# Sliding-window attention: the transposes of a block's probabilities go ahead of the previous block's product with the values

## The chip, the cores and the metric

The kernel runs on one core of a Trainium2 chip. The metric is the time of one execution on the device in microseconds (us), the median of several runs. TensorE is called PE here, VectorE DVE, ScalarE ACT, GpSimd POOL and the queue that issues DMAs SP, as the profile does.

## What is computed

A small decoder trunk over one sequence of 1024 tokens with 1024 features, float32: a gated mixer and a gated feed-forward network with a causal convolution (layer A), then shared keys and values, sliding-window attention and a second feed-forward network (layer B). The change touches the attention alone:

```python
q = rms_norm(rms_norm(x) @ w_q)          # 16 heads of 64, blocks of 128 tokens
logits = q @ k_band.T * HEAD_DIM ** -0.5  # each block sees its own keys and the previous block's
logits = where(mask, logits + bias, -inf)
m = maximum(max(logits), sink)
p = exp(logits - m)
p = p / (sum(p) + exp(sink - m))
o = p @ v_band
return o @ w_o
```

There are 4 groups of heads (4 query heads that share one key and value head) and 8 blocks of 128 tokens, so 32 blocks (group, n).

## The kernel before

Every engine runs its own list of instructions in order, and the lists meet in semaphores. Products in float32 precision are made of three matmuls on operands split into a high and a low part (`three`, L1849 to L1851): ACT copies the high part (`..._hi`), DVE or POOL subtracts to get the low part (`..._lo`).

The attention loops over groups (function `core(j, first)` on each engine; group 0 stands alone as `first`, groups 1 to 3 are a loop), and in each over blocks n. One block goes through the engines like this:

- PE, `q_transpose`: four transposes of the queries into bank 6; ACT copies them (`q_copy`). PE, `logits` (L2148, L2149): eight matmuls of 256 columns into banks 0 and 1.
- DVE (L1763): adds the bias to the logits, writes them to `lg` (two buffers, by n % 2) and takes their maximum; L1770 and L1771 form the exponent's offset. ACT (L1149, L1151): the exponentials and their sums. DVE (L1777, L1778): the reciprocal of the denominator. POOL, `probabilities` (L655): multiplies, semaphore `p_done`.
- PE, `p_transpose(m)` (L2172): transposes the probabilities of block m into banks 2 and 3, eight transposes (four for m = 0, which has no previous block), semaphore `pT_full`. ACT, `p_upper` (L1106): `pT_hi`. DVE, `p_lower` (L1713): `pT_lo`, which reads banks 2 and 3 once more, semaphore `pT_ready`.
- PE, `weighted(m)`: the product with the values, six matmuls of 512 columns (three for m = 0) from `pT_hi` and `pT_lo` into bank 7, semaphore `o_full`. ACT, `o_upper` (L1113): `o_hi`. DVE, `o_lower` (L1721): `o_lo`, semaphore `o_ready`.

`pT_hi`, `pT_lo`, banks 2 and 3, and bank 7 exist once, for one block at a time.

The blocks overlap by the order written out in each list. In step n, PE does `q_transpose(n+1)`; in the groups behind the first, and in the last two steps of the first, one or two output steps (`step_out`, twelve matmuls for two: the product of the previous group's `o_hi`, `o_lo` with `w_o`, added to `xT` by DVE at L1312); `logits(n+1)`; then `weighted(n-2)` and `p_transpose(n-1)`. In step n, DVE does the logits of n, `p_lower(n-2)`, the additions of the output steps, the denominator of n, and `o_lower(n-2)`. ACT does `p_upper(n-2)`, `q_copy(n+1)`, the exponentials of n, and `o_upper(n-2)`. The output steps of block 2 and block 6 wait for `o_ready`, since they begin on another half of the tokens. Block 7 of a group and the transposes of block 7 fall into the start of the next group, before its first step; that part, and the tail behind the last group, stand in lines of their own.

Counts of semaphores are kept by `blk`: `pe.wait_ge(pT_ready, blk.now(-1))` in step n waits until block n-2's `pT_lo` is done.

Of the kernel before, what the change touches and what calls it, by code (L numbers as in the profile page):

```python
# [10 lines left out]
NCH = T // P  # L11
# [129 lines left out]
def build(nc, x_t, w_av, w_au, w_ao, w_f_in, w_f_out, w_kv, w_q, w_o, w_s, b_s, params, c_dram, x_dram, out_t):  # L141
    ctx = ExitStack()
    with ctx:
        def sem(name):
            return ctx.enter_context(nc.semaphore(name))
# [200 lines left out]
        pT_ready = sem("pT_ready")  # L346
# [1472 lines left out]
        def _(pe):  # L1819
# [27 lines left out]
            def three(out, w_h, w_l, m_h, m_l, start, stop, **kw):  # L1847

                nc.tensor.matmul(out, w_h, m_h, start=start, stop=False, **kw)  # L1849
                nc.tensor.matmul(out, w_h, m_l, start=False, stop=False, **kw)  # L1850
                return nc.tensor.matmul(out, w_l, m_h, start=False, stop=stop, **kw)  # L1851
# [279 lines left out]
            blk, grp = Count(), Count()  # L2131

            def q_transpose(off):
                pe.wait_ge(q2_ready, blk.now(off))
                for h in range(QPK):
                    mm = nc.tensor.transpose(banks[:, 6, h * P:(h + 1) * P],
                                             q2[:, h, :, :].rearrange("p a d -> p (a d)").bitcast(F32),
                                             ident[:, :])
                mm.then_inc(qT_full, 1)

            def logits(n, off):
                pe.wait_ge(qT_done, blk.now(off))
                if n:
                    pe.wait_ge(lg_done, blk.now(off - 1))
                k0 = max(n - 1, 0) * P
                for h in range(QPK):
                    to = banks[:, h // 2, h % 2 * 256:(h % 2 + 1) * 256]
                    nc.tensor.matmul(to, qT[:, h, :], kT_hi[:, k0:k0 + 256], start=True, stop=False)  # L2148
                    mm = nc.tensor.matmul(to, qT[:, h, :], kT_lo[:, k0:k0 + 256], start=False, stop=True)  # L2149
                mm.then_inc(lg_full, 1)  # L2150

            def weighted(m, wait_o):

                pe.wait_ge(pT_ready, blk.now(-1))
                if wait_o:
                    pe.wait_ge(o_ready, blk.now(-2))
                if m in (0, 4):
                    pe.wait_ge(vd_ready, grp.now() * 2 - (1 if m == 0 else 0))
                keys = (1,) if m == 0 else (0, 1)
                for b in keys:  # L2160
                    v = m - 1 + b
                    mm = three(banks[:, 7, :], vd_hi[:, v, :, :].rearrange("p a d -> p (a d)"),
                               vd_lo[:, v, :, :].rearrange("p a d -> p (a d)"),
                               pT_hi[:, b, :], pT_lo[:, b, :], b == keys[0], b == 1)
                mm.then_inc(o_full, 1)

            def p_transpose(m):

                pe.wait_ge(p_done, blk.now())
                for b in ((1,) if m == 0 else (0, 1)):  # L2170
                    for h in range(QPK):
                        mm = nc.tensor.transpose(banks[:, 2 + b, h * P:(h + 1) * P],  # L2172
                                                 lg[:, m % 2, h, b, :], ident[:, :])
                mm.then_inc(pT_full, 1)
# [4 lines left out]
            def step_out(n, which):  # L2179
                half, dt = step_outs(n)[which]  # L2180
                if which == 0:
                    if n == 0 or n == 6:
                        slot = 1 if n == 0 else 0
                        pe.wait_ge(w_ready[slot], use[slot].add())
                    if n == 6:
                        pe.wait_ge(o_ready, blk.now(-2))
                    if n == 2:
                        pe.wait_ge(o_ready, blk.now(-2))
                attn_out(half, dt)

            def core(j, first):
                if not first:
                    step_out(0, 0)
                    pe.wait_ge(lg_done, blk.now())
                pe.wait_ge(kdup_done, grp.add())
                for n in range(NCH):
                    mm = nc.tensor.transpose(banks[:, n // 4, n % 4 * P:(n % 4 + 1) * P],
                                             kdup[:, n, :, :].rearrange("p a d -> p (a d)"), ident[:, :])
                mm.then_inc(kT_full, 1)
                if first:  # L2200
                    pe.wait_ge(cols_free[1], cols[1].now())
                q_transpose(1)
                if not first:
                    weighted(6, True)
                    p_transpose(7)
                pe.wait_ge(kT_ready, grp.now())
                logits(0, 1)
                for n in range(NCH):
                    if n + 1 < NCH:
                        q_transpose(2)  # L2210
                    if (n and not first) or n >= 6:
                        step_out(n, 0)
                    if not first or n >= 6:
                        step_out(n, 1)
                    if n + 1 < NCH:
                        logits(n + 1, 2)
                    if n >= 2 or (n == 1 and not first):
                        weighted((n - 2) % NCH, not first or n > 2)
                    if n:
                        p_transpose(n - 1)  # L2220
                    blk.add()

            core(0, True)
            loop(1, NKV - 1, [(use[0], 1), (use[1], 1), (blk, NCH), (grp, 1), (outs[0], NCH), (outs[1], NCH)],
                 lambda j: core(j, False))
            step_out(0, 0)
            weighted(6, True)
# [76 lines left out]
```

## Time and profile before

| | us |
|---|---|
| median of 3 runs | 2156.25 (2155.83 to 2158.32) |
| profiled execution | 2151.52 |
| its span, first to last instruction | 2149.7 |
| PE busy (matmuls) | 2019.0, 94% |
| DVE busy | 1391.1, 65% |
| ACT busy | 907.1, 42% |
| POOL busy | 444.9, 21% |

The attention blocks lie between about 1190 and 1445 us of the span. Each line of a timeline gives the start in us from the span's start, the duration in us, engine, line, operation, what it writes and reads, and in brackets how long the engine had been idle and which instruction released it. A `x8` merges eight neighbours of a kind. The granted clock (PEclk) is a share of the full 2.4 GHz.

### The profile page before, as it was taken

How to read it: one execution, taken by the hardware profiler on the slowest of the kernel's cores; microseconds unless marked ns; L12 is line 12 of the kernel's file. 1: busy time of each engine (PE TensorE's matmuls, PEld its weight loads, DVE VectorE, ACT ScalarE, POOL GpSimd, SP SyncE). 2: the span in 40 equal slices, each digit the busy share in tenths (PEclk: the TensorE clock that was granted, in tenths of full speed). 3: DMA queues.
4: the chain of work that ended last, by engine and by line, in shares of the span. 5: the costliest groups of instructions: out<-in, count | busy, mean ns of one | idle time of the engine just before them, and what ended most of it. 6: DMA issues, size and time to landing. Idle time of an engine off the chain costs nothing.

```text
span 2149.7 us, 29145 instructions
## 1 busy us (share of the span) xinstructions
PE 2019.0 (94%) x9972; PEld 1703.1 (79%) x9972; DVE 1391.1 (65%) x2035; ACT 907.1 (42%) x1533; POOL 444.9 (21%) x315
## 2 busy tenths in 40 slices
PE   5999699899999999999799698879899999999999
PEld 4988578788888888888799577767688888888887
DVE  5345557878888773443543577779888788863433
ACT  4233334544444433343311567764544444443332
POOL 3000001233333300000520344422233333300000
PEclk9999899999999999999899899999999999999999
DMA  3111043122222145333011000012122122254433
GB/s 141 40 50 49 20 156 118 41 78 97 78 78 91 65 171 210 144 143 113 30 51 59 20 1 20 20 59 79 59 79 88 68 98 78 88 207 164 175 144 121
DMA packets 44719, 192.95 MB, mean 90 GB/s; under 512 B 4336, under 2 KB 4464, under 8 KB 32368
## 3 DMA queue, kind: packets, MB, share of 16 engines
q1 hardware_dynamic: 44656, 192.12, 24.6%
q8 instruction: 38, 0.62, 0.1%
q14 instruction: 25, 0.20, 0.0%
HBM read 156.45 MB, written 35.65 MB: 89 GB/s over the span
## 4 chain that ended last, share of the span: by engine, by line
PE 81%; DVE 12%; issue 3%; ACT 3%; POOL 1%; DVEq 0%; ACTq 0%; POOLq 0%
PE banks L1849 27%; PE banks L1851 26%; PE banks L1850 26%; DVE lg L1763 2%; DVE t_lo L1429 1%; DVE pT_lo L1713 1%; DVE t_sum L1616 1%; DVE t_sum L1419 1%; DVE o_lo L1721 1%; ACT o_hi L1113 1%; POOL nrm L559 1%; DVE small L1770 0%; DVE fw_lo L1411 0%; DVE xT L1518 0%; PE banks L1936 0%
## 5 line engine op out<-in xcount | busy, mean ns | idle before, releaser
L1849 PE MATMUL banks<-t_hi,fw_hi 128*128 128x512 f32 x1952 | 763.3, 391 | 18.6 <-DVE fw_lo L1472 17.0
L1851 PE MATMUL banks<-t_hi,fw_lo 128*128 128x512 f32 x1952 | 760.9, 390 | 0.0
L1850 PE MATMUL banks<-t_lo,fw_hi 128*128 128x512 f32 x1920 | 748.7, 390 | 0.0
L1849 PEld LDWEIGHTS banks<-t_hi,fw_hi 128*128 128x128 f32 x1952 | 367.6, 188 | 99.5 <-DVE fw_lo L1472 17.7
L1851 PEld LDWEIGHTS banks<-t_hi,fw_lo 128*128 128x128 f32 x1952 | 367.5, 188 | 76.7
L1850 PEld LDWEIGHTS banks<-t_lo,fw_hi 128*128 128x128 f32 x1920 | 361.5, 188 | 75.1 <-issue 0.5
L1567 DVE TENSOR_TENSOR fw_lo<-raw,fw_hi 128x512 fp32r<-128x512 f32 x176 | 121.7, 693 | 267.1 <-ACT fw_hi L960 267.0
L960 ACT ACTIVATE fw_hi<-raw 128x512 fp32r<-128x512 f32 x176 | 110.9, 631 | 299.7 <-PE banks L1851 299.7
L578 POOL TENSOR_TENSOR nrm<-raw 128x512 f32<-128x512 f32 x40 | 53.7, 1344 | 748.8 <-DVE fw_lo L1472 437.6
L916 ACT ACTIVATE xT<-xT,par 128x1024 f32<-128x1024 f32 x88 | 109.3, 1245 | 161.5 <-DVE xT L1498 118.2
L1511 DVE SCALAR_TENSOR_TENSOR xT<-xT,par 128x1023 f32<-128x1023 f32 x88 | 151.4, 1721 | 0.0
L1219 DVE TENSOR_TENSOR w_lo<-w_raw,w_hi 128x1024 fp32r<-128x1024 f32 x45 | 58.9, 1309 | 139.3 <-ACT w_hi L695 80.1
L1472 DVE TENSOR_TENSOR fw_lo<-raw,fw_hi 128x512 fp32r<-128x512 f32 x120 | 122.0, 1017 | 24.4 <-ACT fw_hi L890 24.4
L890 ACT ACTIVATE fw_hi<-nrm 128x512 fp32r<-128x512 f32 x160 | 99.9, 625 | 68.2 <-PE banks L1851 68.2
L1472 DVE TENSOR_TENSOR fw_lo<-nrm,fw_hi 128x512 fp32r<-128x512 f32 x160 | 110.0, 688 | 23.6 <-ACT fw_hi L890 20.2
L1849 PE MATMUL banks<-w_hi,h_hi_b 128*128 128x256 f32 x384 | 112.6, 293 | 7.6 <-DVE h_lo_b L1274 4.0
L1849 PE MATMUL banks<-h_hi_a,w_hi 128*128 128x512 f32 x256 | 102.0, 398 | 18.2 <-DVE w_lo L1219 18.2
L1518 DVE SCALAR_TENSOR_TENSOR xT<-xT,par 128x1022 f32<-128x1022 f32 x88 | 116.0, 1318 | 0.3
L1850 PE MATMUL banks<-w_lo,h_hi_b 128*128 128x256 f32 x384 | 110.9, 289 | 0.0
L1851 PE MATMUL banks<-w_hi,h_lo_b 128*128 128x256 f32 x384 | 110.9, 289 | 0.0
L584 POOL TENSOR_TENSOR nrm<-nrm,raw 128x512 f32<-128x512 f32 x40 | 86.9, 2174 | 86.6 <-DVE fw_lo L1472 86.6
L1850 PE MATMUL banks<-h_lo_a,w_hi 128*128 128x512 f32 x256 | 101.0, 395 | 0.0
(169 smaller groups left out, 3282.0 us busy)
## 6 DMA issues: line engine op xcount, KB each, us to landing
raw<-in_w_f_in SPq DMA_DIRECT2D x44, 1024.0 KB, 4.8
raw<-in_w_f_out SPq DMA_DIRECT2D x44, 1024.0 KB, 4.8
c_scratch<-xT SPq DMA_DIRECT2D x44, 512.0 KB, 2.6
c_raw<-c_scratch SPq DMA_DIRECT2D x44, 512.0 KB, 5.6
w_raw<-in_w_ao SPq DMA_DIRECT2D x16, 512.0 KB, 3.3
x_scratch<-xT SPq DMA_DIRECT2D x4, 2048.0 KB, 7.2
xT<-x_scratch SPq DMA_DIRECT2D x4, 2048.0 KB, 13.4
xT<-in_x_t SPq DMA_DIRECT2D x16, 256.0 KB, 6.7
```

What stands on the lines that cost most here:

```text
L584: nc.gpsimd.tensor_tensor(w_sum(3), w_sum(1), a12, ALU.add).then_inc(sums_done, 1)
L890: nc.scalar.activation(fw_hi[n % RING_F], weight(q, source), ACT.Copy).then_inc(fw_hi_done, 1)
L916: nc.scalar.activation(y_row(q, r), z_row(q, r), ACT.Identity, bias=par[:, bass.ds(tile + (conv + 6 * FT), 1)], scale=par[:, bass.ds(tile ...
L960: nc.scalar.activation(fw_hi[u], raw[g % 2][:, u, :], ACT.Copy).then_inc(fw_hi_done, 1)
L1219: nc.vector.tensor_tensor(w_lo[:, slot, :], w_raw[:, slot, :], w_hi[:, slot, :].bitcast(F32), ALU.subtract).then_inc(w_ready[slot], 1)
L1472: nc.vector.tensor_tensor(fw_lo[n % RING_F], weight(q, PRODUCTS[p][0]), fw_hi[n % RING_F].bitcast(F32), ALU.subtract).then_inc(fw_ready, 1)
L1511: link(nc.vector.scalar_tensor_tensor(out=y[:, 1:T], in0=z[:, 0:T - 1], scalar=par[:, bass.ds(i * 2 + (q * FT + r + conv + 2 * FT), 1)], i ...
L1518: nc.vector.scalar_tensor_tensor(out=y[:, 2:T], in0=z[:, 0:T - 2], scalar=par[:, bass.ds(i * 2 + (q * FT + r + conv), 1)], in1=y[:, 2:T], ...
L1567: nc.vector.tensor_tensor(fw_lo[u], raw[g % 2][:, u, :], fw_hi[u].bitcast(F32), ALU.subtract).then_inc(fw_ready, 1)
L1849: nc.tensor.matmul(out, w_h, m_h, start=start, stop=False, **kw)
L1850: nc.tensor.matmul(out, w_h, m_l, start=False, stop=False, **kw)
L1851: return nc.tensor.matmul(out, w_l, m_h, start=False, stop=stop, **kw)
```

## The change

In each step n of `core` on PE, `p_transpose(n-1)` is issued ahead of `weighted(n-2)`. Because the transposes write banks 2 and 3, from which DVE makes `pT_lo` of block n-2, PE now waits for `pT_ready` of block n-2 before them; `weighted` has kept its own wait for the same value. This applies to steps 2 to 7 of every group and to step 1 of the groups behind the first (there the product is block 7's of the group before, and the transposes are block 0's). The starts of the groups, where `weighted(6)` stands before `p_transpose(7)`, and the tail behind the last group are as before. ACT, DVE, POOL and SP are unchanged.

```diff
--- before.py
+++ after.py
@@ -2214,10 +2214,13 @@
                         step_out(n, 1)
                     if n + 1 < NCH:
                         logits(n + 1, 2)
-                    if n >= 2 or (n == 1 and not first):
-                        weighted((n - 2) % NCH, not first or n > 2)
+                    old = n >= 2 or (n == 1 and not first)
+                    if old:
+                        pe.wait_ge(pT_ready, blk.now(-1))
                     if n:
                         p_transpose(n - 1)
+                    if old:
+                        weighted((n - 2) % NCH, not first or n > 2)
                     blk.add()
 
             core(0, True)
```

## Rows read from the trace of the kernel before

**Rows 1.** the page, busy time of each engine, its share of the span, instructions.

```profile
PE 2019.0 (94%) x9972; PEld 1703.1 (79%) x9972; DVE 1391.1 (65%) x2035; ACT 907.1 (42%) x1533; POOL 444.9 (21%) x315
```

**Rows 2.** windows of the attention: busy time by engine, granted clock (PEclk), DMA.

```profile
1200.00:1240.00 40.00, 27.70 (x147) 23.72 (x148) 25.86 (x88) 26.30 (x79) 17.57 (x14) 0.86 0.04 14
...
1240.00:1320.00 80.00, 70.83 (x408) 59.18 (x407) 63.01 (x198) 56.05 (x154) 34.39 (x27) 1.00 0.04 14
```

**Rows 3.** waits, 1190 to 1460 us: who waits for whom, total, times, longest.

```profile
DVE o_lo L1721 <- ACT o_hi L1113: 31.7, 28, 2.2
...
ACT o_hi L1113 <- PE banks L1851: 29.6, 31, 4.8
...
PE banks L1849 <- DVE pT_lo L1713: 19.5, 17, 2.2
...
DVE pT_lo L1713 <- ACT pT_hi L1106: 5.5, 4, 1.6
...
ACT pT_hi L1106 <- PE banks L2172: 0.6, 1, 0.6
```

**Rows 4.** timeline, a steady block; start, duration, instruction, [idle before, releaser].

```profile
1335.05 1.22 DVE L1713 TENSOR_TENSOR pT_lo<-banks,pT_hi 128x1024 fp32r<-128x1024 f32 x1
...
1336.32 0.50 PE L1849 MATMUL banks<-pT_hi,vd_hi 128*128 128x512 f32 x1
...
1337.81 1.03 PE L2172 MATMUL banks<-ident,lg 128*128 128x128 f32 x8
...
1338.01 0.77 ACT L1113 ACTIVATE o_hi<-banks 64x256 fp32r<-64x256 f32 x2 [0.67 <-PE banks L1851]
...
1338.81 0.86 DVE L1721 TENSOR_TENSOR o_lo<-banks,o_hi 64x256 fp32r<-64x256 f32 x2 [1.06 <-ACT o_hi L1113]
...
1339.81 0.48 DVE L1763 CUSTOM_DVE_ANT_0 lg<-banks,bias_j,small 128x256 f32<-128x256 f32 x1
...
1341.55 0.17 DVE L1770 TENSOR_SCALAR small<-small 128x4 f32<-128x4 f32 x1
...
1341.83 1.22 DVE L1713 TENSOR_TENSOR pT_lo<-banks,pT_hi 128x1024 fp32r<-128x1024 f32 x1
```

**Rows 5.** timeline of POOL, the same block's probabilities.

```profile
1331.47 1.90 POOL L655 TENSOR_TENSOR lg<-lg,small 128x1024 f32<-128x1024 f32 x1 [2.93 <-DVE small L1778]
```

**Rows 6.** timeline of PE and DVE, blocks 6 and 7.

```profile
1354.50 0.47 PE L1849 MATMUL banks<-o_hi,w_hi 128*128 128x512 f32 x1 [0.49 <-issue]
...
1356.56 1.22 DVE L1713 TENSOR_TENSOR pT_lo<-banks,pT_hi 128x1024 fp32r<-128x1024 f32 x1
...
1358.29 0.40 PE L1849 MATMUL banks<-pT_hi,vd_hi 128*128 128x512 f32 x1
...
1359.68 1.03 PE L2172 MATMUL banks<-ident,lg 128*128 128x128 f32 x8
...
1360.47 0.48 PE L1849 MATMUL banks<-o_hi,w_hi 128*128 128x512 f32 x1
...
1365.61 0.50 PE L1849 MATMUL banks<-pT_hi,vd_hi 128*128 128x512 f32 x1 [2.16 <-DVE pT_lo L1713]
```

**Rows 7.** PE at the lower clock: timeline, and the window of five us.

```profile
1209.79 1.74 PE L2172 MATMUL banks<-ident,lg 128*128 128x128 f32 x8
...
1426.04 0.62 PE L1849 MATMUL banks<-pT_hi,vd_hi 128*128 128x512 f32 x1 [2.17 <-DVE pT_lo L1713]
...
1428.59 1.57 PE L2172 MATMUL banks<-ident,lg 128*128 128x128 f32 x8
...
1429.92 0.48 PE L1849 MATMUL banks<-o_hi,w_hi 128*128 128x512 f32 x1
...
1425.00:1430.00 5.00, 3.96 (x15) 3.26 (x15) 2.80 (x6) 2.81 (x11) 1.90 (x1) 0.66 0.57 210
```

**Rows 8.** timeline of PE, four transposes of a group's first block.

```profile
1324.60 0.60 PE L2172 MATMUL banks<-ident,lg 128*128 128x128 f32 x4
...
1325.03 0.60 PE L2136 MATMUL banks<-ident,q 128*128 128x128 f32 x4
```

## The prediction, made before the changed kernel ran

> **What bounds the kernel now.** I read the page first: PE is busy 94% of the span [rows 1], so one is tempted to count PE's work alone. The change adds and removes no work on PE, so the question is what the attention stage waits for, and that is read from the stage. In the windows, PE is busy only 27.70 of 40 us in the first head group and 70.83 of 80 us behind it [rows 2]: it has holes of a tenth to a third there. The waits of the stretch name them [rows 3]: PE's first product waits for DVE's `pT_lo` 19.5 us in 17 times, ACT's `o_hi` waits for PE's products 29.6 us in 31 times, and DVE's `o_lo` waits for ACT's `o_hi` 31.7 us in 28 times. Three engines that wait for each other in a ring: the stage is bound by a loop of latencies, not by an engine.
>
> The timeline of one steady block lets the reader walk that loop [rows 4]. DVE starts `pT_lo` at 1335.05; PE starts the product at 1336.32 (1.27 later, 0.05 after `pT_lo` ends); six matmuls later ACT starts `o_hi` at 1338.01 (1.69); DVE starts `o_lo` at 1338.81 (0.80); being in order, DVE starts the next block's logits (L1763) only then, at 1339.81 (1.00); L1770 follows at 1341.55 (1.74) and the next `pT_lo` at 1341.83 (0.28). Sum 1.27 + 1.69 + 0.80 + 1.00 + 1.74 + 0.28 = 6.78 us, and the distance between the two `pT_lo` is 6.78 us: nothing else sets the block's pace. The transposes (L2172) start at 1337.81, behind the product, and nothing on the loop waits for them: they lie beside ACT's `o_hi` and DVE's `o_lo`.
>
> **The change, part by part.** (1) *Order.* In blocks n = 2..7 eight transposes, and in n = 1 of groups 1 to 3 four, go ahead of the six matmuls (three for block 0). No instruction is added but a wait; no DMA is issued by either step, so SP's queue isn't touched, and POOL's only link is `p_done`, below.
>
> (2) *The new wait.* PE must wait for `pT_ready` of block n-2 before the transposes, since they write the banks 2 and 3 that `pT_lo` still reads. So the transposes can't fill the hole ahead of the product: hole and wait stay where they were, and what follows is longer. Queued behind the waiting instruction are the transposes, the product, the next `q_transpose` and output steps; ACT's `p_upper` waits for the first, `o_upper` for the second. The product's own wait finds its value there already. What the extra wait instruction costs no row shows: at least nothing, at most the 0.05 us that PE took to react to `pT_lo` [rows 4], times 27 is 1.3 us. I take nothing, since the one reaction is only moved.
>
> (3) *The other wait that comes earlier*, `p_done` of block n-1: POOL multiplied block 2's probabilities from 1331.47 to 1333.37 [rows 5], for transposes at 1337.81 [rows 4]. It is over 3 us early at the new place too, so it costs nothing; if that cover went, POOL's 1.90 us would come into the loop.
>
> (4) *The product starts later.* From the first of eight transposes to a matmul of 512 columns behind them, as it will be, is 0.79 us (1359.68 to 1360.47 [rows 6]), and 1.33 in the slow case below (1428.59 to 1429.92 [rows 7]). The transposes' own duration by the row, 1.03 [rows 4], is the other end: it would hold if the product could not overlap their ends. I take 0.79, since the pair of rows has the same kinds in the same order. Four transposes: 1324.60 to 1325.03, 0.43 [rows 8]. All of this enters the loop, between `pT_lo` and `o_hi`: 6.78 + 0.79 = 7.57.
>
> Does a slack swallow it? DVE's idle 1.06 us ahead of `o_lo` [rows 4] is no slack: DVE sits there until `o_hi` ends, so a later `o_hi` moves `o_lo`, the logits and the next `pT_lo` one for one. PE was late in some blocks rather than waiting. In block 6 `pT_lo` started at 1356.56, so PE could have begun at 1357.83, and began at 1358.29 [rows 6]. But its lateness came from `o_lo` too, for which the output step of block 6 waited (until 1354.50 [rows 6]); block 2 is alike. The transposes still stand between that step and the product, so the whole 0.79 counts there as well. Block 7 has no logits and waits 2.16 us for `pT_lo` at 1365.61 [rows 6]; that wait grows by what is added.
>
> What is late next: PE. After the product come `q_transpose` and the output steps, which are no longer delayed by the transposes, so PE arrives at the next logits some 0.8 us earlier relative to the loop, and waits for `lg_done`, then again for `pT_lo`. PE's holes grow by 0.8 us a block, off the path.
>
> (5) *What comes earlier*: `pT_full` of block n-1, by the six matmuls, 1.49 us (1336.32 to 1337.81 [rows 4]). ACT takes `p_upper` only behind `o_upper` of n-2, and that now ends later; ACT waited for the transposes once, 0.6 us [rows 3]. Gain between nothing and 0.6; I take nothing.
>
> (6) *The clock.* PE's granted clock falls where PE stands idle: the product of block 7 in the last group, after 2.17 us of waiting, took 2.55 us (1426.04 to 1428.59) instead of 1.49 and its transposes 1.57 instead of 1.03, in a stretch of granted clock 0.66 [rows 7], that is in part at 1.2 GHz. One such stretch prolongs the new loop by (2.55 - 1.49) + (1.33 - 0.79) = 1.6 us. In the first group, whose mean clock is 0.86 [rows 2], two blocks of six ran their product or transposes slow (the first with transposes of 1.74 at 1209.79 [rows 7]); with the last group's that is three in 24. With longer holes there can be more: between none and about seven, up to 11 us. I take one, 1.6 us.
>
> The Trainium skill, TensorE: Matmul & The Clock Gate, Part 4: PE-mode transpose, says that transposes don't count as busy PE in the usual way and that the full clock doesn't engage for them. Here eight of them took 1.03 us in the fast block and 1.57 in the slow stretch, so the trace doesn't agree: they run at both levels. By the rule every block's transposes would cost the slow price and the sum would be some 11 us more (a rival below has this price).
>
> **Sum.** 21 blocks x 0.79 = 16.6; 3 slow ones x 1.33 = 4.0; 3 x 0.43 = 1.3; clock 1.6: 23.5, say 24 us. The profiled execution took 2151.52 us (span 2149.7); with the change 2175.5. The median of the runs is 2156.25, 4.7 above the profiled one; the same 24 us on it give 2180. Behind the attention every stage begins when the last output step is through, so the shift goes through to the end.
>
> **Rivals.** *Absorbed by PE's holes (5%).* If the loop isn't the bound and the order only shuffles idle time, the time stays 2156. For it: PE's total work is the same, and PE is near full (70.83 of 80). Against it: 6.78 = 6.78.
>
> *Faster: the probabilities are ready sooner (4%).* If ACT's `p_upper` and with it `pT_lo` were what ends last, an earlier `pT_full` would shorten blocks. The place is the group's start, where DVE waits for `pT_hi` 5.5 us in 4 times [rows 3]; all of it gone with the 0.6 of ACT gives 2156 - 6 = 2150. It decides only if the transposes end later than ACT is free from `o_upper`; but ACT waited for them once in 32, so the other waits for `pT_hi` have another cause on ACT.
>
> *The clock breaks down (10%).* PE's hole in the steady blocks grows from 0.3 to over 1 us of 7.6. If that is enough to lose the full clock there too, ten more slow stretches cost 16 us: 2156 + 22 + 16 = 2194. For it: three losses in the present trace. Against: the groups behind the first lose 9.2 of 80 us to holes as it is, at clock 1.00 [rows 2].
>
> *Transposes always slow when first (3%)*, behind a wait, whatever the cause: 24 x 1.33 [rows 7] + 1.3 + clock 1.1 = 34 us, 2190.
>
> **How the numbers follow.** 78% for the forecast, whose own spread is 2170 (a third of the blocks hide it after all: 24 x 2/3 x 0.79 + 1.3 = 14) to 2190 (the bounds of clock and wait together: 21.9 + 11 + 1.3 = 34). This is also the range; outside it lie the rivals with 2156, 2150 and 2194. A difference of 0.2%, about what a measurement of this kernel can tell from none, is 4 us: slower 91%, within 5%, faster 4%.
>
> **What would show it.** Right: in the steady block the `pT_lo` are 7.5 to 7.7 us apart; the transposes start 0.05 us after `pT_lo` ends; DVE's wait for `o_hi` rises from 1.06 to about 1.9 us a block, over 50 us in all; PE has two waits a block. Wrong: if the distance stays at 6.8 us with transposes ahead of the product, my loop isn't the bound; if it grows by far more than 0.9 at granted clock 1.00, the transposes wait for something that I judged early; if it shrinks, `p_upper` was the end of it. If the steady blocks fit and the total is off, the clock term is the mistake.

## The result and the profile after

The changed kernel takes 2188.57 us (median of 4 runs, 2180.64 to 2189.48) against 2156.78 for the kernel before: 1.0139 times, 95% interval 1.0114 to 1.0163, so 31.8 us by the medians (25 to 35 by the interval). That is the forecast direction and inside the range, about 8 us more than the 24 that were taken. The profiled execution took 2189.48 us, its span 2187.8; against the profiled execution before, one of the quicker ones, the span is 38.1 us longer.

The page's line for PE first, then the windows that answer to [rows 2] (busy us of PE, PEld, DVE, ACT, POOL; granted clock; DMA).

```profile
PE 2036.5 (93%) x9972; PEld 1715.3 (78%) x9972; DVE 1391.8 (64%) x2035; ACT 906.9 (41%) x1533; POOL 444.4 (20%) x315
```

```profile
1200.00:1240.00 40.00, 24.82 (x106) 21.86 (x107) 21.25 (x77) 22.66 (x70) 15.94 (x13) 0.63 0.04 14
1240.00:1320.00 80.00, 67.76 (x356) 55.39 (x355) 53.09 (x168) 46.37 (x132) 28.62 (x21) 0.94 0.02 8
```

As many matmuls as before, but PE is busy 17.5 us longer: the same instructions ran longer. The clock of the first window fell from 0.86 to 0.63. The second, which here takes in the end of the first group too, has 0.94 instead of 1.00. Since the blocks now lie later, a fair comparison cuts both traces at the same `pT_lo`: from the first of the first group to the seventh, and from there to the last of all. Before, then after:

```profile
1207.62:1249.80 42.18, 31.08 (x168) 25.86 (x169) 27.54 (x91) 29.05 (x83) 16.61 (x12) 0.92 0.04 13
1249.80:1437.97 188.17, 166.82 (x935) 139.04 (x936) 148.01 (x455) 127.92 (x355) 81.70 (x59) 0.99 0.05 17
```

```profile
1209.27:1263.62 54.35, 39.37 (x168) 32.99 (x169) 27.26 (x91) 29.04 (x83) 16.63 (x12) 0.72 0.03 10
1263.62:1474.26 210.64, 175.58 (x935) 144.03 (x936) 147.76 (x455) 127.73 (x355) 81.59 (x59) 0.95 0.05 15
```

The numbers of matmuls agree (168 and 935). The first group is 12.2 us longer, at a clock of 0.72 instead of 0.92; the rest is 22.5 us longer, at 0.95 instead of 0.99. PE is busy 17.1 of these 34.6 us; the other 17.6 are longer holes.

The waits that answer to [rows 3], over 1190 to 1490 us:

```profile
DVE o_lo L1721 <- ACT o_hi L1113: 67.5, 28, 4.3
ACT o_hi L1113 <- PE banks L1851: 65.6, 32, 4.8
...
PE banks L2172 <- DVE pT_lo L1713: 20.0, 18, 3.0
...
PE banks L2148 <- DVE small L1763: 19.6, 17, 3.3
```

PE's wait for `pT_lo` has only moved, from the product to the transposes (19.5 to 20.0). DVE's wait for `o_hi` has doubled. PE's second wait, for the logits' bank, comes 17 times rather than the 8 times of before:

```profile
PE banks L2148 <- DVE small L1763: 11.9, 8, 2.6
```

The timeline of a steady block, to be laid beside [rows 4]:

```profile
1289.72 1.22 DVE L1713 TENSOR_TENSOR pT_lo<-banks,pT_hi 128x1024 fp32r<-128x1024 f32 x1
...
1290.99 1.09 PE L2172 MATMUL banks<-ident,lg 128*128 128x128 f32 x8 [0.26 <-DVE pT_lo L1713]
...
1291.84 0.48 PE L1849 MATMUL banks<-pT_hi,vd_hi 128*128 128x512 f32 x1
...
1293.52 0.77 ACT L1113 ACTIVATE o_hi<-banks 64x256 fp32r<-64x256 f32 x2 [1.51 <-PE banks L1851]
...
1294.32 0.86 DVE L1721 TENSOR_TENSOR o_lo<-banks,o_hi 64x256 fp32r<-64x256 f32 x2 [1.90 <-ACT o_hi L1113]
...
1295.31 0.48 DVE L1763 CUSTOM_DVE_ANT_0 lg<-banks,bias_j,small 128x256 f32<-128x256 f32 x1
...
1297.16 0.35 PE L2148 MATMUL banks<-kT_hi,qT 128*128 128x256 f32 x1 [0.49 <-DVE small L1763]
...
1297.34 1.22 DVE L1713 TENSOR_TENSOR pT_lo<-banks,pT_hi 128x1024 fp32r<-128x1024 f32 x1
```

The two `pT_lo` are 7.62 us apart (6.78 before, 7.57 forecast). Every distance is the old one (1.27, then product to `o_hi` 1.68, 0.80, 0.99), but for the 0.85 us between the transposes and the product. PE is idle for 0.26 + 0.49 us of this block. A slow one, step 7 of group 2:

```profile
1393.89 1.97 PE L2172 MATMUL banks<-ident,lg 128*128 128x128 f32 x8 [3.02 <-DVE pT_lo L1713]
1395.52 0.78 PE L1849 MATMUL banks<-pT_hi,vd_hi 128*128 128x512 f32 x1
```

After 3.02 us of idleness the transposes take 1.63 us to the product rather than 0.85. Ten of the 24 steps with eight transposes show them at over 1.5 us, seven more than the three slow steps before: five of the first group's six, and five of the steps 5 and 7 of the groups behind it. Whether such a hole costs the clock differs from one time to the next: in a kernel that has the new order in groups 1 to 3 alone (e1 below), the same 3.02 us in step 7 of group 2 were followed by transposes at full speed.

```profile
1375.37 1.09 PE L2172 MATMUL banks<-ident,lg 128*128 128x128 f32 x8 [3.02 <-DVE pT_lo L1713]
```

### The profile page after: what moved, and what is told of

It reads as the page before. It is cut to its first block, busy times and chain, and to the rows that moved or that the text cites. A ratio compares the mean times of both kernels' runs of the same rounds, so it can differ in the third digit from the quotient of the medians.

```text
span 2187.8 us, 29172 instructions
## 1 busy us (share of the span) xinstructions
PE 2036.5 (93%) x9972; PEld 1715.3 (78%) x9972; DVE 1391.8 (64%) x2035; ACT 906.9 (41%) x1533; POOL 444.4 (20%) x315
## 4 chain that ended last, share of the span: by engine, by line
PE 81%; DVE 11%; issue 3%; ACT 3%; POOL 1%; DVEq 0%; ACTq 0%; POOLq 0%
PE banks L1849 26%; PE banks L1850 26%; PE banks L1851 26%; DVE lg L1763 2%; PE banks L2172 2%; DVE t_lo L1429 1%; DVE pT_lo L1713 1%; DVE t_sum L1616 1%; DVE t_sum L1419 1%; POOL nrm L559 1%; DVE o_lo L1721 1%; ACT o_hi L1113 1%; DVE fw_lo L1411 0%; DVE small L1770 0%; DVE xT L1518 0%
```

## Experiments

Theory A is that of the prediction: the transposes stand in the loop `pT_lo`, product, `o_hi`, `o_lo`, logits, and longer holes of PE cost clock besides. Rival B: it is nearly all clock. Rival C: transposes behind a wait cost PE more, whatever the other engines do. Each ratio is against runs of the kernel before on the same chip.

**Which groups.** The order ahead in groups 1 to 3 only (e1), or in the first only (e2):

```diff
+                    ahead = not first        # e2: ahead = first
-                    if old:
+                    if old and ahead:
                         pe.wait_ge(pT_ready, blk.now(-1))
-                    if n:
+                    if n and ahead:
                         p_transpose(n - 1)
                     if old:
                         weighted((n - 2) % NCH, not first or n > 2)
+                    if n and not ahead:
+                        p_transpose(n - 1)
```

> The changed order in groups 1 to 3 only; the first group keeps the old order. Theory A (the transposes are put into the loop pT_lo, product, o_hi, o_lo, logits, and longer holes of PE cost clock besides): the 3 x (0.43 + 6 x 0.8) = 16 us of the loop stay, and some us of clock in the blocks 7; the first group's 12 us go. 2172 to 2178, +16 to +22. Rival B (all of the loss is the clock, which falls in the first group): nothing but the blocks 7 is left, under 2163. Rival C (the transposes cost PE more behind a wait, the same in every block): 21 of 27 steps, +24 to +25.

> The changed order in the first group only. Theory A: 6 x 0.8 = 5 us of the loop and 5 to 8 us of clock, +10 to +13, 2167 to 2170. Rival B: all of the loss beyond the blocks 7, +25 or more. Rival C (the same price in every block): 6 of 27 steps, +7.

Measured: e1 2171.84 us, ratio 1.0096 (1.0071 to 1.0122), 17.9 us by the medians; e2 2162.33 us, 1.0046 (1.0030 to 1.0063), 8.4 us. The groups with a clock near 1.00 bear the larger part, so B falls. Between A and C the intervals don't decide (e1 15 to 26 us, e2 6 to 14): e1 lies with A, while e2's 8.4 is under the 10 to 13 that A gave and nearer to C's 7. The two add up to 26.3 us, 5.5 short of the whole change; with intervals this wide that shows nothing either way.

**The clock.** Unused matmuls ("fillers") in PE's holes, in the steps 0 to 5 of the first group and in step 7 of every group: six in each hole of the changed kernel (e3), 13 (e7), and six in the kernel before (e4).

```diff
+            def filler(bank, k=6):           # e7: k=13
+                for _ in range(k):
+                    nc.tensor.matmul(banks[:, bank, :], kT_hi[:, 0:P], kT_hi[:, 0:HALF], start=True, stop=True)
...
                         q_transpose(2)
+                    if first and n < 6:
+                        filler(4)
...
                         logits(n + 1, 2)
+                    else:
+                        filler(6)
```

> The changed kernel with six more matmuls of 512 columns (kT_hi by kT_hi, result unused) in PE's holes: in the steps 0 to 5 of the first group behind q_transpose, and in step 7 of each group ahead of the wait for pT_lo. They lie beside DVE's work. Theory A: the clock term goes, the loop's term stays: +17 to +23, 2174 to 2180, granted clock near 1.00 in the first group. Rival B (clock alone): back to 2157 or below. A theory without the clock: 2188 as the changed kernel, or more.

> The kernel before with the same six matmuls in the same places. Theory A: the three slow stretches go, at some 1 to 2 us each: -3 to -6, 2151 to 2154. If the holes are too short for the fillers, 0 or some us slower. Rival without the clock: no gain, same or slower.

> The changed kernel with 13 unused matmuls in place of six in each hole, some 3 us at full clock, which is nearly the whole hole ahead of the logits. Theory A: the first group keeps the full clock and its blocks come down to the loop's 7.6 to 7.7 us: 2172 to 2178; the clock is then the rest of the 32 us. A theory in which the first group's blocks are long for another reason than the clock: the blocks stay at 9 us and the time at 2179 or above.

Measured: e3 2178.99 us, ratio 1.0119 (1.0099 to 1.0139), 25.0 us and so 2 more than A had at most; e7 2175.11, 1.0104 (1.0087 to 1.0121), 21.9 us; e4 2152.10, 0.9991 (0.9981 to 1.0002), no difference that can be told, where A had 3 to 6 us less. The windows of the first group say why six were too few; e3, then e7:

```profile
1200.00:1245.00 45.00, 32.66 (x168) 26.56 (x167) 23.77 (x87) 26.47 (x81) 17.62 (x13) 0.88 0.04 12
```

```profile
1200.00:1245.00 45.00, 40.35 (x226) 33.50 (x225) 27.72 (x94) 28.09 (x83) 18.57 (x13) 1.00 0.04 13
```

In the steps whose hole has no other work, PE's wait ahead of the logits was up to 3.25 us in the changed kernel, 1.87 with six matmuls and 0.27 with 13 (in this order, one step of each):

```profile
1227.05 0.55 PE L2148 MATMUL banks<-kT_hi,qT 128*128 128x256 f32 x1 [3.25 <-DVE small L1763]
```

```profile
1228.62 0.36 PE L2148 MATMUL banks<-kT_hi,qT 128*128 128x256 f32 x1 [1.87 <-DVE small L1763]
```

```profile
1223.01 0.36 PE L2148 MATMUL banks<-kT_hi,qT 128*128 128x256 f32 x1 [0.27 <-DVE small L1763]
```

With six the clock was 0.88, with 13 it was 1.00. The first group's blocks (us from the `pT_lo` of each step to the next one) came down with it, four of them to the loop's length:

| step | 2 | 3 | 4 | 5 | 6 | 7 |
|---|---|---|---|---|---|---|
| before | 7.61 | 6.79 | 7.64 | 6.79 | 7.14 | 6.21 |
| changed | 8.93 | 9.02 | 9.77 | 9.98 | 8.02 | 8.63 |
| changed, 13 fillers (e7) | 7.65 | 7.62 | 7.61 | 7.62 | 8.01 | 7.35 |

In step 2 the kernel before had slow transposes of its own ([rows 7]). Step 3 of e7 in the timeline:

```profile
1215.57 1.21 DVE L1713 TENSOR_TENSOR pT_lo<-banks,pT_hi 128x1024 fp32r<-128x1024 f32 x1
1223.19 1.22 DVE L1713 TENSOR_TENSOR pT_lo<-banks,pT_hi 128x1024 fp32r<-128x1024 f32 x1
```

7.62 us, to the digit that of the steady block. The fillers add work to PE and change nothing else, and the blocks got shorter where the clock rose. What the filled kernel still loses, 21.9 us (19 to 26), is in the main the loop's term, though one slow step is left in its profile (9.22 us instead of 7.61). By the medians the other 10 of the 31.8 us are the clock's. That figure is rough, since the two intervals overlap. Between the profiled executions the clock's part is larger: of the 34.6 us that the attention's blocks got longer, e7 has 19.9, so 14.8 went with the fillers, 8.5 of them in the first group.

**Half the transposes.** The four of the previous keys ahead of the product, the four of the own keys behind it (e8).

```diff
-            def p_transpose(m):
+            def p_transpose(m, keys=None):
...
-                for b in ((1,) if m == 0 else (0, 1)):
+                for b in keys or ((1,) if m == 0 else (0, 1)):
...
-                mm.then_inc(pT_full, 1)
+                if keys != (0,):
+                    mm.then_inc(pT_full, 1)
...
-                    if n:
-                        p_transpose(n - 1)
+                    if n >= 2:
+                        p_transpose(n - 1, (0,))
                     if old:
                         weighted((n - 2) % NCH, not first or n > 2)
+                    if n:
+                        p_transpose(n - 1, (1,))
```

> Half a dose: of the eight transposes the four of the previous keys go ahead of the product, the four of the own keys stay behind it; the new wait stays. Theory A: half the loop's term, 24 x 0.42 = 10 us, and less of the clock's: +10 to +17, 2165 to 2172; steady blocks 7.2 us apart. If the cost is the new wait or the change of order as such and not the transposes' length: +20 or more.

Measured: 2162.36 us, ratio 1.0046 (1.0028 to 1.0063), 9.2 us by the medians (6 to 14), a little under the 10 to 17 that A had and far from 20: the wait and the change of order are still there, and the cost went with the transposes' length. The steady blocks:

```profile
1277.70 1.22 DVE L1713 TENSOR_TENSOR pT_lo<-banks,pT_hi 128x1024 fp32r<-128x1024 f32 x1
...
1284.87 1.22 DVE L1713 TENSOR_TENSOR pT_lo<-banks,pT_hi 128x1024 fp32r<-128x1024 f32 x1
```

7.17 us apart, 0.39 over the old distance, where eight transposes gave 0.84.

**The loop opened at DVE.** `o_lower` of the steps 2, 3, 4 and 6 goes into the next step, behind its logits, in the changed kernel (e5) and in the kernel before (e6).

```diff
-            def o_lower(m):
-                dve.wait_ge(o_hi_done, blk.now(-1))
+            def o_lower(m, off=-1):
+                dve.wait_ge(o_hi_done, blk.now(off))
...
+                    if n in (3, 4, 5, 7):
+                        o_lower(n - 3, -2)
                     if old:
                         p_lower((n - 2) % NCH)
...
-                    if old:
+                    if old and n not in (2, 3, 4, 6):
                         o_lower((n - 2) % NCH)
```

> The changed kernel, with DVE's o_lower of steps 2, 3, 4 and 6 moved into the next step, behind its logits and ahead of its pT_lo; so in 16 of the 27 changed steps the logits no longer wait for o_hi, and the loop is open there. Theory A (the transposes cost because they stand in that loop): these steps lose the transposes' 0.8 us and more; PE's own work, some 6.5 us a step in groups 1 to 3, is then the bound. About 12 us less in groups 1 to 3 and 10 us or more in the first group, 2160 to 2170. Rival C (the transposes cost PE itself, behind a wait, whatever DVE does): 2185 to 2190 as before the move. Where moving o_lower makes another wait, both fail.

> The kernel before, with o_lower moved in the same way: what the old order gains by the open loop. Theory A: in groups 1 to 3 little (6.78 to 6.5 us in 12 steps, some 3 us, and up to 1 us in the steps with slow small DVE operations), in the first group 1 to 2 us in each of 4 steps: 2142 to 2150. The difference to the changed kernel with the same move shrinks from 32 us to 10 to 18. Rival C: it stays at 30.

Measured: e5 2151.42 us, ratio 0.9990 (0.9980 to 0.9999); e6 2167.46, 1.0058 (1.0038 to 1.0078). Both expectations failed in size, and e6 in its sign: with this move the new order is the faster one by 16 us. C is out: the same transposes ahead of the product cost nothing against the kernel before in e5, and C had 2185 or more. The waits of e6 (its lines are two further down: L2174 are the transposes) show the link that I had left out:

```profile
DVE small L1759 <- PE banks L2174: 26.3, 18, 4.2
DVE o_lo L1721 <- ACT o_hi L1113: 18.1, 12, 3.2
```

DVE's logits wait not only for `o_lower` but for `pT_full` too, since they overwrite the buffer of `lg` that the transposes read. Freed of `o_hi`, DVE in e6 waits for the transposes, which there stand behind the product:

```profile
1281.54 1.23 DVE L1713 TENSOR_TENSOR pT_lo<-banks,pT_hi 128x1024 fp32r<-128x1024 f32 x1
...
1285.49 0.06 DVE L1759 MEMSET small<- 128x1 f32 x1 [1.25 <-PE banks L2174]
...
1287.47 0.67 DVE L1771 TENSOR_TENSOR small<-small 128x4 f32<-128x4 f32 x1
1288.06 0.85 DVE L1721 TENSOR_TENSOR o_lo<-banks,o_hi 64x256 fp32r<-64x256 f32 x2
1288.94 1.22 DVE L1713 TENSOR_TENSOR pT_lo<-banks,pT_hi 128x1024 fp32r<-128x1024 f32 x1
```

The block takes 7.40 us: one wait has taken the other's place. DVE is held until 3.95 us behind the start of `pT_lo`, where in [rows 4] it was held until 3.76, and it still has both `o_lo` and the logits to do behind that. Most of the rest of the 0.62 us is L1771, which took 0.16 us in the block of [rows 4]:

```profile
1341.75 0.16 DVE L1771 TENSOR_TENSOR small<-small 128x4 f32<-128x4 f32 x1
```

Why it is slower at its new place was not tested. A part of e6's loss is clock: its first group is 6.1 us longer than in the kernel before, at a clock of 0.82 instead of 0.92 and with transposes of up to 1.91 us. In e5 the transposes come first, and the same stretch has no wait ahead of the logits:

```profile
1274.88 1.23 DVE L1713 TENSOR_TENSOR pT_lo<-banks,pT_hi 128x1024 fp32r<-128x1024 f32 x1
...
1277.64 0.06 DVE L1759 MEMSET small<- 128x1 f32 x1
...
1279.74 0.86 DVE L1721 TENSOR_TENSOR o_lo<-banks,o_hi 64x256 fp32r<-64x256 f32 x2
1280.79 1.22 DVE L1713 TENSOR_TENSOR pT_lo<-banks,pT_hi 128x1024 fp32r<-128x1024 f32 x1 [0.19 <-ACT pT_hi L1106]
```

5.91 us at clock 1.00, as in e6's block, with PE busy all of it and DVE 5.56. The block of [rows 4], with the same work, comes first, then this one:

```profile
1335.05:1341.83 6.78, 6.68 (x39) 5.67 (x39) 5.52 (x19) 4.75 (x14) 2.63 (x2) 1.00 0.00 0
```

```profile
1274.88:1280.79 5.91, 5.91 (x37) 5.19 (x36) 5.56 (x18) 4.13 (x14) 2.64 (x2) 1.00 0.00 0
```

The loop is no longer the bound there. But in the steps 1, 5 and 7, where `o_lower` wasn't moved, e5 still pays for the transposes ahead (in group 1: 7.24, 7.84 and 7.05 us instead of 6.86, 6.79 and 6.21).

**Both, where they belong together.** Transposes ahead in the steps 2, 3, 4 and 6 alone (and in step 1 of the first group, which has no product), with the moved `o_lower` (e9), and the same with six fillers (e10). `ahead` is used as in e1, `o_lower` as in e5:

```diff
+                    ahead = n in (2, 3, 4, 6) or not old
```

> Both moves, only where they belong together: in the steps 2, 3, 4 and 6, where o_lower goes behind the next logits, the transposes go ahead of the product; in the steps 1, 5 and 7, where the logits still wait for o_hi, they stay behind it. Theory A, as the first two of these kernels have mended it (whichever DVE's next logits wait for last, o_hi or pT_full, must come first on PE): against the changed kernel with the moved o_lower, the 3 x (0.43 + 2 x 0.85) + 1.7 = 8 us of the unmoved steps go: 2140 to 2146, 7 to 13 us under the kernel before. If the order ahead is good in every step once o_lower is moved in some: 2151 or more.

> The same with six unused matmuls in the holes of the first group and in step 7. Theory A: 2 to 4 us less than without them by the clock, 2137 to 2144. If the holes are filled by now or the fillers delay the logits: no gain, or some us slower.

Measured: e9 2142.87 us, ratio 0.9950 (0.9933 to 0.9966), 9 us under the kernel before; e10 2140.86, 0.9941 (0.9924 to 0.9957). Both lie in the range that the mended theory gave; whether the fillers add anything the intervals don't tell. In e9's waits both of DVE's are smaller than in the kernel before (31.7) and in e6 (26.3), and a third has grown from 5.5 us, that for ACT's `pT_hi`:

```profile
DVE pT_lo L1713 <- ACT pT_hi L1106: 15.1, 17, 1.6
...
DVE o_lo L1721 <- ACT o_hi L1113: 15.0, 14, 2.3
...
DVE small L1759 <- PE banks L2174: 2.8, 8, 1.2
```

## Why the prediction was right, and where not

- *What bounds the kernel.* Right: a loop of latencies, not PE's total. The half dose moved the block by 0.39, the whole by 0.84, and opening the loop at DVE took the cost away (e8, e5). PE's busy time alone would not show this: PE counts as busy for 6.68 of the 6.78 us of the block in [rows 4], and yet a block with the same work took 5.91 us in e5.
- *The wait* (2). Right: 19.5 us at the product became 20.0 us at the transposes; the hole stayed unfilled.
- *`p_done`* (3). Right: POOL appears in no wait of PE's transposes.
- *The term of the loop* (4). Right: 0.85 us a step rather than 0.79. With the first group's clock held at 1.00 the loss is 21.9 us (e7), against 16.6 + 4.0 + 1.3 = 21.9 forecast; the agreement to the digit is luck, since the fillers also do away with most of the slow steps that the kernel before has, and e7 has one of its own.
- *What comes earlier* (5). "I take nothing" holds for this kernel. But I looked only for who waits for `pT_full` now. DVE waits for it as well, and it is covered only because `o_hi` came later in the same engine's list. That cover is what e6 took away (26.3 us of waits for the transposes), and with the earlier `pT_full` of e9 2.8 us of them are left.
- *The clock* (6). This is the term that was mis-sized: "I take one, 1.6 us"; it was seven more slow steps, about 10 us by the medians and 15 between the profiled executions, so at or above the top of the bounds that I had given ("up to 11 us"). The slow steps themselves cost 1.3 to 2.4 us each against e7 rather than 1.6. The total still fell into the range, but only just (2188.57 of 2190). Step (4) said that PE's holes grow by 0.8 us a block; in the first group they grew from [rows 2]'s third of the time, and there five of six steps ran slow. I priced the holes as off the path and the clock as an accident of its own, when the clock fell where the holes grew: PE's idleness costs nothing until it costs the clock of the matmuls that are on the path. Chance remains in it, since equal holes of 3.02 us were followed by slow transposes or by fast ones.
- *Rivals.* Absorbed, and faster by `pT_full`: both out in the kernel as changed. The clock's breakdown in every steady block did not come: holes of 0.49 and 0.26 us a block, rather than the "over 1 us" that I had written, left the clock at 1.00 (1289.72 to 1297.34 us), and behind the first group it fell only in the steps 5 and 7. Slow transposes whenever they come first: out, 0.85 us at full clock.

## What to carry to other kernels

When engines with fixed orders wait for each other in a ring, move an instruction on the busiest of them only after asking which of its results closes the ring: here the product did, so whatever goes ahead of it is paid in full, although PE had idle time on either side. When a wait is taken away on one engine, look up what that engine's next instruction waits for besides; the order elsewhere has to fit the wait that is left. And count the growth of a hole on TensorE as a cost where the granted clock is already below 1.00 in the same stretch, and at the longest holes elsewhere: here the clock also fell at the 1.38 and 3.02 us of steps 5 and 7.

## What the runs showed of the hardware beyond what was expected

With 13 more matmuls in each hole than the changed kernel has, PE's first group ran at clock 1.00 instead of 0.64 (1200 to 1245 us) and the kernel lost 21.9 rather than 31.8 us against the kernel before, although nothing uses what the fillers compute. With six, waits of about 1.9 us ahead of the logits were left and the clock was 0.88: three of the group's six steps still ran their transposes in 1.56 to 1.97 us. Equal holes did not always end alike: after 3.0 us of idleness in step 7 the transposes took 1.54, 1.09 and 1.97 us in the three later groups of e1.
